# A hybrid encoder step: high and low parts in DRAM tensors of their own, and an earlier read-out of finished tiles by VectorE

### What does this kernel compute?

```
aq, ak, av, bq, bk, bv, cq, ck, cv, dq, dk, dv, df = split(rmsnorm(x) @ w_in)
A: z = q k / 8;  w = exp(log_sigmoid(z) + sum of -softplus(z) over later keys);  out = w v
B: softmax over a 128-key window with a sink column, two query heads to a k/v head
C: p = softmax(q1 k1 + bias), softmax(q2 k2 + bias);  w = p0 - lam * p1;  out = rmsnorm(w v)
D: softmax(q k + f_q - f_k);  out = w v
h = h + concat(A, B, C, D) @ w_out;  h = h + relu(hn @ w_up)^2 @ w_down
h = h + sigmoid(h @ w_ple_gate) * (p @ w_ple_proj);  y = rmsnorm(h)
```

### What was edited?

Two parts.

The high and the low rows get a DRAM tensor each, so a store writes 128 rows that follow each other, and the loads pick up the halves (or, in C, the quarters) of a head one by one: 8 loads a job in place of 5, in C 16 in place of 7. In VectorE's step, the read-out of tile s-3 goes ahead of the maxima or sums of tile s; and the preparation of the next job's bias or gates goes from step 6 to step 7 of a job.

```diff
@@ -67,9 +67,11 @@
 
 
         vrows = nc.dram_tensor("value_rows", (TILES * P, 896), F32).ap()
-        q2 = {g: nc.dram_tensor(f"q_turned_{g}", (4 * P, TILES * P), F32).ap() for g in GROUPS}
-        k2 = {g: nc.dram_tensor(f"k_turned_{g}", ((2 if g == "B" else 4) * P, TILES * P), F32).ap() for g in GROUPS}
-        kc2 = {g: nc.dram_tensor(f"k_cache_turned_{g}", ((2 if g == "B" else 4) * P, DEC_B * (P if g == "B" else PAST)), F32).ap() for g in GROUPS}
+        PARTS = ("hi", "lo")
+        q2 = {g: [nc.dram_tensor(f"q_turned_{g}_{n}", (2 * P, TILES * P), F32).ap() for n in PARTS] for g in GROUPS}
+        k2 = {g: [nc.dram_tensor(f"k_turned_{g}_{n}", ((1 if g == "B" else 2) * P, TILES * P), F32).ap() for n in PARTS] for g in GROUPS}
+        kc2 = {g: [nc.dram_tensor(f"k_cache_turned_{g}_{n}", ((1 if g == "B" else 2) * P, DEC_B * (P if g == "B" else PAST)), F32).ap()
+                   for n in PARTS] for g in GROUPS}
         heads = nc.dram_tensor("head_rows", (TILES * P, D), F32).ap()
         toep = nc.dram_tensor("bias_rows", (8, P * BAND), F32).ap()
         fcum_p = nc.dram_tensor("fcum_prompt", (4, SEQ), F32).ap()
@@ -243,10 +245,6 @@
 
             def k_turned(f):
                 return max(TURN_AT[u] for _, u in TURN_LIST if u[0] == "k" and u[1] == f) + 1
-
-            def parts(dst, g, part):
-
-                return dst.rearrange("(x u d) c -> u x d c", u=2, d=HALF[g])[part]
 
             with nc.Block() as block:
                 @block.sync
@@ -419,17 +417,17 @@
                         if u[0] == "c":
                             g, y = CACHE_LOADS[u[1]]
                             act.wait_ge(c_read, x + 1)
-                            dst = kc2[g][2 * P * u[2]:2 * P * u[2] + 2 * P, 512 * y:512 * y + 512]
                             n = caches_before(x) % CR
                             for part in range(2):
-                                act.dma_start(parts(dst, g, part), chl[:, n, part, :].bitcast(F32)).then_inc(st_c[n], 16)
+                                act.dma_start(kc2[g][part][P * u[2]:P * u[2] + P, 512 * y:512 * y + 512],
+                                              chl[:, n, part, :].bitcast(F32)).then_inc(st_c[n], 16)
 
                     def qk_out(m):
                         _, g, kind, pair, _, n = QK[m]
                         act.wait_ge(qk_lo, m + 1)
-                        dst = (k2 if kind == "k" else q2)[g][2 * P * pair:2 * P * pair + 2 * P, GT * n:GT * n + GT]
+                        dst = (k2 if kind == "k" else q2)[g]
                         for part, src in enumerate((stage_hi(m), stage_lo(m))):
-                            act.dma_start(parts(dst, g, part), src.bitcast(F32)).then_inc(st_q[m % 2], 16)
+                            act.dma_start(dst[part][P * pair:P * pair + P, GT * n:GT * n + GT], src.bitcast(F32)).then_inc(st_q[m % 2], 16)
                     x = 0
                     for m, (blk, g, kind, pair, col, n) in enumerate(QK):
                         if m:
@@ -814,7 +812,7 @@
             WHERE = {c: n for n, c in enumerate(ORDER)}
 
             def loads(g):
-                return (7 if g == "C" else 5) + {"A": 0, "B": 10, "C": 10, "D": 2 + DEC_B}[g]
+                return (16 if g == "C" else 8) + {"A": 0, "B": 10, "C": 10, "D": 2 + DEC_B}[g]
 
             def job_of(g, e):
                 return JOBS.index((g, e))
@@ -915,18 +913,19 @@
                             x = job % 2
                             kvh = j if g == "B" else h
                             done = q[f"job_in{x}"]
-                            half = HALF[g]
-                            own = q2[g][bass.ds(P * h, P), :]
-                            keys_ = k2[g][bass.ds(P * kvh, P), :]
-
+                            half, n = HALF[g], P * cached(g)
                             sp.wait_ge(q["o_full"], at("o_full", TILES * (job - 1)))
-                            sp.dma_start(kt[:, x, :].bitcast(F32), keys_).then_inc(done, 16)
-                            sp.dma_start(qt[0][:, x, :].bitcast(F32), own).then_inc(done, 16)
-                            for y in range(0, P, 2 * half):
-                                for to, of in ((y, y + half), (y + half, y)):
-                                    sp.dma_start(qt[1][to:to + half, x, :].bitcast(F32), q2[g][bass.ds(P * h + of, half), :]).then_inc(done, 16)
-                            n = P * cached(g)
-                            sp.dma_start(ks[:, x, :, 0:n].bitcast(F32), kc2[g][bass.ds(P * kvh, P), :].rearrange("p (b n) -> p b n", b=DEC_B)).then_inc(done, 16)
+                            for m in range(HD // half):
+                                own, at_hi, at_lo = bass.ds(HD * h + half * m, half), 2 * half * m, 2 * half * m + half
+                                of_k = bass.ds(HD * kvh + half * m, half)
+                                for part, to in ((0, at_hi), (1, at_lo)):
+                                    sp.dma_start(kt[to:to + half, x, :].bitcast(F32), k2[g][part][of_k, :]).then_inc(done, 16)
+                                    sp.dma_start(qt[0][to:to + half, x, :].bitcast(F32), q2[g][part][own, :]).then_inc(done, 16)
+                                for part, to in ((1, at_hi), (0, at_lo)):
+                                    sp.dma_start(qt[1][to:to + half, x, :].bitcast(F32), q2[g][part][own, :]).then_inc(done, 16)
+                                for part, to in ((0, at_hi), (1, at_lo)):
+                                    sp.dma_start(ks[to:to + half, x, :, 0:n].bitcast(F32),
+                                                 kc2[g][part][of_k, :].rearrange("p (b n) -> p b n", b=DEC_B)).then_inc(done, 16)
                             if e == 0:
                                 v, nb = GROUPS.index(g) % 2, DEC_B * cached(g)
                                 w = HD if g == "B" else P
@@ -1245,24 +1244,24 @@
                             g_out = group(s - 3) if 3 <= s < NT + 3 else None
                             if g_out == "B":
                                 sum_with_sink(s - 3)
+                            if g_out in ("B", "C", "D"):
+                                sum_reciprocal(s - 3)
+                            if 3 <= s < NT + 3:
+                                out(s - 3)
                             if s < NT:
                                 (stick_breaking if group(s) == "A" else maximum)(s)
                             if of_c:
                                 sum1_reciprocal(s - 1)
-                            if g_out in ("B", "C", "D"):
-                                sum_reciprocal(s - 3)
                             if s < NT and group(s) == "B":
                                 maximum_with_sink(s)
                             if of_c:
                                 map_factor(s - 1)
                             if of_c:
                                 combine(s - 1)
-                            if 3 <= s < NT + 3:
-                                out(s - 3)
                             if 2 <= s < NT + 2 and group(s - 2) == "A":
                                 evacuate_tile(nc.vector, nc.vector.tensor_copy, s - 2)
                             nxt = s // TILES + 1
-                            if s % TILES == 6 and nxt < len(JOBS) and JOBS[nxt][0] != "A":
+                            if s % TILES == 7 and nxt < len(JOBS) and JOBS[nxt][0] != "A":
                                 (sample_gates if JOBS[nxt][0] == "D" else bias)(nxt)
                             if s >= 6 and is_sample(s - 6) and group(s - 6) == "C":
                                 norm(JOBS[(s - 6) // TILES][1])
```

### What does the profiler show before the change?

One profiled execution on the slowest core, in us unless ns is written; L12 is line 12 of the kernel. 1 busy time (PEld: TensorE's weight loads), 2 busy tenths in 40 slices (PEclk: granted clock), 3 DMA queues, 4 the chain that ended last, 5 costly groups with the idle time before them and its releaser, 6 DMA issues. The chain is left out here.

```text
span 2440.8 us, 28206 instructions
## 1 busy us (share of the span) xinstructions
PE 1879.6 (77%) x10134; PEld 1690.2 (69%) x10134; DVE 852.3 (35%) x1619; ACT 646.4 (26%) x1387; POOL 90.8 (4%) x178
## 2 busy tenths in 40 slices
PE   7452445524386768867678799999999999999898
PEld 6452445513365657857568688999999999999687
DVE  5110112101125535665356344333333333333334
ACT  5110001101015424454334333112222122122226
POOL 0000000000000000100000110000000000000000
PEclk9776687857696767976669899999999999999999
DMA  6221223411114453523533421111211111111202
GB/s 196 79 83 52 70 94 117 128 62 63 62 68 139 112 145 86 146 82 92 154 85 90 156 91 61 36 35 35 70 35 35 35 58 47 35 35 43 70 26 91
DMA packets 149340, 195.27 MB, mean 80 GB/s; under 512 B 40128, under 2 KB 103296, under 8 KB 149188
## 3 DMA queue, kind: packets, MB, share of 16 engines
q1 hardware_dynamic: 104200, 131.63, 17.9%
q10 hardware_dynamic: 37228, 36.05, 4.3%
q0 software_dynamic: 7776, 25.76, 3.4%
HBM read 143.17 MB, written 54.81 MB: 81 GB/s over the span
## 5 line engine op out<-in xcount | busy, mean ns | idle before, releaser
L111 PE MATMUL up<-xt_hi,w_hi_even 128*128 128x384 f32 x768 | 258.1, 336 | 1.9 <-PEq L1427 1.9
L113 PE MATMUL up<-xt_hi,w_lo_even 128*128 128x384 f32 x768 | 257.7, 336 | 0.0
L112 PE MATMUL up<-xt_lo,w_hi_even 128*128 128x384 f32 x768 | 257.6, 335 | 0.0
L113 PE MATMUL down<-w_hi_odd_b,hidden_lo 128*128 128x512 f32 x576 | 224.5, 390 | 0.0
L112 PE MATMUL down<-w_lo_odd_b,hidden_hi 128*128 128x512 f32 x576 | 224.5, 390 | 0.0
L111 PE MATMUL down<-w_hi_odd_b,hidden_hi 128*128 128x512 f32 x576 | 224.0, 389 | 0.0
L1374 PE MATMUL outs<-v_rows,probs_turned 128*128 128x64 f32 x984 | 158.5, 314 | 76.4 <-DVE head_out L1231 48.2
L1374 PEld LDWEIGHTS outs<-v_rows,probs_turned 128*128 128x128 f32 x984 | 150.5, 232 | 90.0 <-DVE head_out L1231 45.6
L642 PE MATMUL tp<-cst,x_normed 128*128 128x128 f32 x56 | 12.6, 348 | 243.7 <-ACT x_normed L449 242.4
L642 PEld LDWEIGHTS tp<-cst,x_normed 128*128 128x128 f32 x56 | 8.4, 176 | 247.2 <-issue 244.5
L1634 DVE TENSOR_TENSOR h_rows<-down,h_rows 128x1024 f32<-128x1024 f32 x72 | 88.2, 1225 | 237.0 <-PE down L113 237.0
(11 more groups left out here) (262 smaller groups left out, 3761.2 us busy)
## 6 DMA issues: line engine op xcount, KB each, us to landing
w_raw<-w_up SPq DMA_DIRECT2D x64, 256.0 KB, 2.9
w_raw<-w_down SPq DMA_DIRECT2D x64, 256.0 KB, 3.0
w_raw<-w_in SPq DMA_DIRECT2D x24, 256.0 KB, 5.3
head_rows<-head_out ACTq DMA_DIRECT2D x16, 288.0 KB, 8.1
head_rows_in<-head_rows POOLq DMA_DIRECT2D x9, 512.0 KB, 4.8
x_rows<-x_prompt SPq DMA_DIRECT2D x8, 512.0 KB, 3.8
k_cache_turned_A<-k_cache_parts ACTq DMA_DIRECT2D x16, 256.0 KB
k_cache_turned_C<-k_cache_parts ACTq DMA_DIRECT2D x16, 256.0 KB
```

The lines of the kernel that those rows point to most:

```text
L111: nc.tensor.matmul(out, xh, wh, start=first, stop=False)
L112: nc.tensor.matmul(out, xh, wl, start=False, stop=False)
L113: return nc.tensor.matmul(out, xl, wh, start=False, stop=last)
```

### How fast was the old version?

| | |
|---|---|
| profiled execution's own time | 2442.39 us |
| span | 2440.8 us |
| PE busy | 1879.6 us (77%) |
| VectorE (DVE) busy | 852.3 us (35%) |
| ScalarE (ACT) busy | 646.4 us (26%) |
| PE busy in 300 to 450 us (projection) | 77.84 us of 150, granted clock 0.78 |
| PE busy in 870 to 1000 us (attention, groups B, C and D) | 97.50 us of 130, granted clock 0.71 |

### What was expected?

The prediction took ScalarE's own stores to bound the projection, and the read-out's wait for the values to delay attention. From 2440 us, 235 off and 115 on gave 2320 us, range 2225 to 2425.

### What happened to the run time?

The kernel now needs 9.2% less time.

The kernel after the change takes 2219.9 us (2219.01 to 2225.64, four runs) against 2444.04 us before (2437.96 to 2456.34, four runs): a ratio of 0.9082, 95% interval 0.904 to 0.9124. Its profiled execution took 2219.72 us, with a span of 2218.1 us.

The account below looks back on a forecast made before the run.

Parts of the forecast that it names:

- The mechanism of the stores: Projection stage: ScalarE is held by its stores in blocks of 64 or 32 rows; one block of 128 rows leaves faster.
- The size of that gain: Projection stage: 6.5 to 7 us a piece, about 100 us less each in A and D, 35 in B and C; 235 off.
- The read-out costs in attention: Attention: VectorE's read-out of tile s-3 waits for values(s-3), delaying maxima and next scores; net 115 us on.
- the sum in group C: Attention, group C: next scores come about 2.6 us later a tile, 95 us more over 36 tiles.
- the tile that the prediction read: Group C before: maxima start at 949.41, values end at 951.62, next scores start at 953.09; expected about 2.6 us later.
- A and D were given 35 us: Attention, groups A and D: an estimated 35 us more from the new order.
- Added load issues taken as free: Attention's loads: the added issues run ahead of need, except a few us at the first job.
- late loads that are waited for were to hide 15 us: Attention: late loads that are waited for now hide about 15 us of the added time.
- The projection's term: Projection stage: faster stores of q, k and cached keys take 235 us off.
- attention's: Attention stage: 95 us more in C, 35 in A and D, about 15 hidden; net 115 us on.
- The way to slower: Projection stage: store issues are long because of memory, so only the serialized read-out remains: 2555 us; chance of slower 0.10.

### Why the gain was larger than forecast

**Main cause.** The change makes the kernel 224 us faster because the stores of q, k and the cached keys became one run of 128 rows each, where they had been two blocks of 64 rows (four of 32 in group C). The issues of the old stores held ScalarE's queue for 394 us of the 589 us of the q and k pieces, half of it in the 52 stores of cached keys; afterwards they take 69 us. ScalarE therefore came late to copy TensorE's results, and TensorE stood still: it waited 242 us for the copies of the k pieces, which it turns next, and was busy for 246 us of the 589. The trace's DMA packets of ScalarE's queue (one packet a row, of 1536 or 2048 bytes) show why an old store was slow. A row of 1536 bytes takes its engine 65 ns before and after, one of 2048 bytes 84 ns, so the memory was no slower. But while any are under way, the two-block stores have on average only 2.0 rows under way at once, the four-block stores of C 3.7, and of the stores of 128 rows 11 to 12, most often 16. So the old stores were under way for some 560 us of the 589, the new ones for some 120 us of 204. The packets name no engine; if each engine moves one row at a time, these are two, four and 16 engines at work.

Three runs bear this out from different sides. With the tensors of their own alone the kernel took 2082.62 us. With the old shared tensors, and each store only issued block by block, it took 2137.45 us. With tensors of their own in which a row was left free behind every block, so that a store was two blocks again, 2.0 rows were under way at once again (3.7 in C), the pieces took 590 us and the kernel, with the new order too, 2607.97 us. Neither the shared tensor nor the interleaved addresses make the old stores slow; the form of the access pattern does.

The Trainium skill, "DMA: Bandwidth & Descriptors", section "Why a DMA increments its semaphore by 16 and not by 1", says that a DMA issued by ScalarE or SyncE is spread over the largest number of engines up to 16 that divides the slowest dimension on both sides. By that rule the stores of before ran on two engines (four in C) and those after on 16; the trace agrees, with 2.0, 3.7 and most often 16 rows under way at once.

**The mechanism of the stores: right.** The prediction read from the different issue times of C and of A, B and D that the blocks were at fault, and took the 2.6 us landing of a plain 512 KB store as the measure for what comes. The parts of 192 KB now land in 1.9 to 4.0 us at the median.

**The size of that gain: the step that failed.** The prediction gave a piece of q or k 6.5 to 7 us after the change, without saying from what, and took 235 us off: 100 each in A and D and 35 in B and C together. Measured are 4.7 us a piece in D (229.0 to 281.1 us, eleven steps). From the first store of a group to the first of the next (in D to its last), A became 135 us shorter, B 62, C 56 and D 132: 385 us, of which B and C alone make 118 where 35 was forecast. The first scores of attention come 378 us sooner (744.6 to 366.2 us); 7 us go between the stages and at the start of the pieces. Two slips of working made the term smaller still: the spans of twelve pieces were divided by twelve, although they hold eleven steps (9.9 and 16.8 us a piece in C and D, not 9.1 and 15.4), and B, whose nine pieces took 11.2 us each before, was left 7 of the 35 us: at 6.75 us a piece B and C together would already have given some 70 us.

What a piece costs once ScalarE no longer holds it up could be read in the trace of before. The old stretch as a whole is no measure: its DMA rate of 80 GB/s and its clock of 0.71 went with the stall. In the new stretch the DMAs move 233 GB/s, and TensorE, busy for 202 of 204 us, is granted 1.00, which is 2.4 GHz throughout. In the timeline of before the products of a piece follow each other at one of two paces:

```profile
...
400.27 0.52 PE L111 MATMUL mm<-xt_hi,w_hi_odd_a 128*128 128x384 f32 x1
...
400.59 0.52 PE L112 MATMUL mm<-xt_lo,w_hi_odd_a 128*128 128x384 f32 x1
...
402.55 0.35 PE L113 MATMUL mm<-xt_hi,w_lo_odd_a 128*128 128x384 f32 x1
...
402.73 0.34 PE L111 MATMUL mm<-xt_hi,w_hi_odd_a 128*128 128x384 f32 x1
...
```

The first two are 0.32 us apart, at a granted clock of 0.50 (1.2 GHz), the last two 0.18 us, at 1.00 (2.4 GHz). A piece has 24 of them: 24 x 0.18 = 4.3 us, an estimate; the 4.7 us measured hold also the turning of k and of the cached keys that TensorE does between the pieces. TensorE had become the limit, and its work at full clock was the term to use.

**The read-out costs in attention: the chain was right, and the sum in group C right partly by luck.** The prediction said that in group C the maxima would have to wait for the read-out, the read-out for the values of three tiles back, and the next scores for both: 2.6 us a tile, 95 us over 36 tiles. Counted from the end of one job's last tile to that of the next (a job is one group and head, nine tiles), C's four jobs took 47.3 + 45.2 + 50.1 + 45.2 = 187.8 us and take 75.3 + 70.1 + 70.2 + 69.8 = 285.4 us, 97.6 us more. In the waits of attention after the change (who waited for whom: us in total, times, longest) the new chain stands out:

```profile
...
DVE head_out L1230 <- PE outs L1373: 236.0, 83, 7.0
...
PE scores L1338 <- ACT probs L1060: 122.5, 46, 18.0
...
PE outs L1373 <- DVE head_out L1230: 0.4, 2, 0.2
...
```

Against 37.1 us before, the read-out waits 236.0 us for the products; the scores wait 122.5 us for exponentials, against 32.0 us; and the wait that the move takes away, TensorE's for the read-out, falls from 48.2 to 0.4 us. With the new order alone the kernel took 2596.31 us, 156 us more than the 2439.97 of before beside it.

But waiting is not all of C's 97.6 us. The jobs of C, two by two, in the view of stretches, before and then after:

```profile
...
895.60:987.90 92.30, 75.25 (x519) 66.57 (x520) 50.36 (x128) 37.02 (x99) 5.99 (x9) 0.73 0.35 96
1203.50:1298.60 95.10, 77.20 (x519) 67.95 (x520) 50.33 (x128) 37.02 (x99) 5.99 (x9) 0.71 0.33 93
...
```

```profile
...
538.20:683.60 145.40, 99.17 (x518) 88.30 (x519) 50.66 (x133) 38.77 (x98) 6.00 (x9) 0.57 0.28 61
926.00:1066.00 140.00, 93.83 (x518) 83.15 (x519) 50.72 (x133) 38.68 (x98) 5.99 (x9) 0.60 0.29 63
...
```

TensorE stands still for 57 us more, and the same matmuls keep it busy for 193 us in place of 152, at a granted clock of 0.57 and 0.60 where it was 0.73 and 0.71. In the tile that the prediction read, the maxima do start 2.55 us later, but the next scores only 1.4 us, which over 36 tiles would be 50 us, an estimate from this one tile. The other 40 us are the longer busy time at the lower clock, for which the prediction had no term: a wait put too high and a clock left out nearly cancel. In all of attention TensorE's busy time grew from 468 to 534 us, at 0.65 against 0.74. A and D were given 35 us, and took 24 and 20 us more by the same count (the first job of A from the first scores on).

**Added load issues taken as free: wrong.** The five loads of a job became eight, and C's seven sixteen. A few us were forecast at the first job, and rightly: TensorE's first wait for the keys of A's cache grew from 23.7 to 28.2 us. The rest was to be free, and late loads that are waited for were to hide 15 us of the slower read-out. With the loads of before the late loads did hide some of it: with the new order alone VectorE's three waits for bias scalars, sinks and gates fell from 54.9 to 31.7 us, and B's jobs, in which C's scalars are waited for, grew by only 3 us. With the new tensors and loads as well these waits are back at 49.3 us, and B's jobs are 14 us longer than before. With the old order of VectorE attention took 630 us with the new loads and 608 without. In the length of attention with the new order they don't show (764 against 762 us), because A's jobs are 9 us shorter with them while B's are 11 us longer; why A's are is open. The parts of the change therefore don't add up: 357 us gained by the one alone and 156 us lost by the other alone would be 201 us, and 224 were measured.

**The sum.** 2440 - 235 + 115 = 2320 was forecast; what the traces show is 2441 - 378 + 156 = 2219. The projection's term was 143 us too small and attention's 41 us, 29 of them in B's jobs, if the 15 us that were to be hidden are counted there: 14 us more came. The first outweighed the second. The way to slower, stores limited by memory, did not come: the same rows at the same addresses left fast once each store was one block.

### What carries over to other kernels?

Where an engine that also computes shows long stretches of "issue" between short instructions, look at the duration of its DMA issues by tensor, add them up, and compare stores of equal bytes whose access patterns begin with a different number of blocks; a store whose pattern begins with 2 or 4 can be made one of 128 rows by its layout in DRAM, or cut into its blocks. When such a stall goes, size the gain by the next engine's work at full clock: the low clock and the low DMA rate of the stalled stretch went away with the stall here. And before an operation is put first in an in-order engine's step, look at what it waits for: freeing a buffer early was worth nothing here, because the wait for it then stood ahead of the work that the critical chain needs, a read-out ahead of the maxima. Where such a wait makes TensorE idle, ask also what a lower clock will cost: in group C its longer busy time was 40 of 98 us.

### What did the runs show of the hardware beyond that?

A store's issue can be short after a pause and long right behind another: 0.52 us for the high part and 4.45 us for the low part of q in group D, in the run with free rows. Where four such stores followed each other, those of the cached keys, the high parts took 4.3 us and the low parts 5.0 us at the median in D. The cost of a slow store was thus paid by ScalarE, which had to issue the next one. Small stores have their own price: 64 rows took 0.62 us to issue where 128 rows took 0.34 to 0.50 us, and with twice to four times the issues the pieces took 283 us in place of 204.
